# Branch C's gate projections in one block, and S5's output side some slots later, in a two-layer decoder step

## The diff under test

The eight gate projections of branch C become slots 24 to 31, and their tanh results are kept in a tile of their own (`th_c`); branch C's eight products follow after slot 31. The two halves of the output powers move from ahead of the layernorm and from slot 1 to slots 6 and 7, the phases from slot 2 to slot 8 with splits between their steps, the lag kernel from slot 3 to 10, the injection and states from 7 and 8 to 11 and 12, the output products from 12 and 14 to 16 and 18, the gated unit from 20 to 26. The loads of `drive` get room over other weights and no longer wait for the output powers; the store of the lag kernel stands behind them. One chunk is split earlier in layer 0, and a product of the initial states stands some splits later.

```diff
-SLOT_N = 24
+SLOT_N = 32
-ST_TRANS, ST_K, ST_U, ST_INJECT, ST_T, ST_Y, ST_Z, ST_GLU = 1, 3, 5, 7, 9, 12, 17, 20
+ST_TRANS, ST_POW, ST_TURNS, ST_K, ST_INJECT, ST_Y, ST_GLU = 1, 6, 8, 10, 11, 16, 26
...
-WO = upto(2, 7)
+GATE_C, BRANCH_C = 44, 44 + KD
+WO = BRANCH_C + KD // 2
+def ahead(s):
+    if s < 8:
+        return 14 + s
+    return upto((s - 8) // 8, s % 8) if s < 24 else GATE_C + s - 24 + 2
...
-                if key == ("gate", l, 0, 6):
+                if key == ("gate", l, 1, 4):
                     self.order += [k for k, _ in self.loads["whole"] if k[1] == l]
...
-        drive = sb("drive", [P, 2 * NST, NCH], where=pl_at)
+        drive = sb("drive", [P, 2 * NST, NCH], where=pl_at + 4 * PL["ws"])
...
+        th_c = sb("th_c", [P, KD, T], where=at[0])
...
                 pool.wait_ge(u_written, 16 * (l + 1))
-                pool.wait_ge(cpow_ready, 2 * (l + 1))
-                pool.wait_ge(bbar_ready, 4 * (l + 1))
+                pool.wait_ge(v_full, V.of[("mixed", l, H_A - 1)][1] + 1)
...
# ScalarE
+                    if k == 2:
+                        dst = th_c[:, m]
+                    else:
+                        dst = th[:, m % 2]
...
                 for m in range(KD):
-                    split(l, upto(2, m))
-                    gate(2, m)
+                    split(l, BRANCH_C + m // 2 + 2)
                     if m:
                         acc_high(m - 1)
...
# VectorE
+                split(0, 3)
...
-                output_powers(0, (9, 10))
                 split(l, 12)
...
                     for k in range(KB):
                         chain(dve.tensor_tensor_scan(lru_d[:, k], lru_a[:, k], lru_i[:, k], 0.0, ALU.mult, ALU.add))
+                        if k == 1:
+                            split(l, 20)
...
-                    if s == 1:
-                        output_powers(1, (16, 16))
-                    if s == 2 and l == 0:
-                        turns(lambda w: None)
+                    if s in (ST_POW, ST_POW + 1):
+                        output_powers(s - ST_POW, s)
+                    if s == ST_TURNS and l == 0:
+                        turns(lambda w: split(l, ahead(s) + w.bit_length() - 2))
                         router_low()
...
                 for m in range(KD):
-                    split(l, upto(2, m))
+                    split(l, BRANCH_C + m // 2 + 2)
                     branch(2, m)
...
# TensorE
                     else:
-                        step(l, (s - 8) // 8, s % 8, *((ya_hi, ya_lo) if s < 16 else (yb_hi, yb_lo)))
+                        project(("gate", l, (s - 8) // 8, s % 8))
+                    if 8 <= s < 24:
+                        branch(l, (s - 8) // 8, s % 8, *((ya_hi, ya_lo) if s < 16 else (yb_hi, yb_lo)))
...
                 for m in range(KD):
-                    step(l, 2, m, yc_hi, yc_lo)
+                    branch(l, 2, m, yc_hi, yc_lo)
```

More of the change, by code:

```diff
@@ L188, in layer @@
             self.split_chunk(("xb", l, m), ("a", a.n))
-        for s in range(NST):
+        for s in range(SLOT_N):
             if s < 8:
@@ L193, in layer @@
                 self.split_chunk(key, ("a", a.n))
+            elif s < 24:
+                self.gate(l, (s - 8) // 8, s % 8)
+                self.branch(l, (s - 8) // 8, s % 8)
             else:
-                self.step(l, 0, s - 8)
+                self.gate(l, 2, s - 24)
             if s == 3:
@@ L201, in layer @@
                     v.take(("mixed", l, h))
-        for m in range(KD):
-            self.step(l, 1, m)
-            if m == ST_GLU - 16:
+            if s == ST_GLU:
                 self.glu(l)
         for m in range(KD):
-            self.step(l, 2, m)
+            self.branch(l, 2, m)
         for m in range(KD):
@@ L230, in glu, with gate, branch @@
                 self.loads["whole"].append((("glu", l, m // 2), ("glu", l, m)))
-    def step(self, l, k, m):
+    def gate(self, l, k, m):
         self.a.take(("gate", l, k, m))
         self.split_chunk(("gate", l, k, m), ("a", self.a.n))
+    def branch(self, l, k, m):
         self.v.take(("branch", l, k, m))
@@ L300, in build @@
         pl = sb("pl", [P, NPL])
-        drive = sb("drive", [P, 2 * NST, NCH], where=pl_at)
+        drive = sb("drive", [P, 2 * NST, NCH], where=pl_at + 4 * PL["ws"])
+        assert PL["wx"] - PL["ws"] == 2 * NST * NCH
         bs_row = sb("bs_row", [P, DB])
@@ L739, in _ @@
                 pool.sem_inc(ends_read, 1)
+                pool.wait_ge(k_ready, l + 1)
+                if l == 0:
+                    pool.wait_ge(k_cleared, 16 * DEPTH)
+                pool.dma_start(k_dram[l, :, :, :, (LC - 1) * HG:].rearrange("g h k n -> (g h) k n"),
+                              kp[:, :, :, :].rearrange("p k j h -> p k (j h)")).then_inc(k_written, 16)
                 pool.wait_ge(k_written, 16 * (l + 1))
@@ L898, in gate @@
                 def gate(k, m):
-                    b, vq, _ = V.of[("branch", l, k, m)]
                     src = evac(("gate", l, k, m), P, T)
[L902 to L907, removed]
+                    if k == 2:
+                        dst = th_c[:, m]
+                    else:
+                        dst = th[:, m % 2]
+                        if m >= 2 or k:
+                            prev = ("branch", l, k, m - 2) if m >= 2 else ("branch", l, 0, m + 6)
+                            act.wait_ge(v_free, V.of[prev][1] + 1)
+                    act.activation(dst, src, ACT.Tanh, scale=0.5, bias=sm("b_gate", l, 8 * k + m, t=half))\
                         .then_inc(a_free, 1)
@@ L914, in _ @@
                 for s in range(SLOT_N):
-                    split(l, 14 + s if s < 8 else upto((s - 8) // 8, s % 8))
+                    split(l, ahead(s))
                     if s < 8:
@@ L939, in _ @@
                         act.activation(lru_d, lru_d, ACT.Sqrt).then_inc(dec_root, 1)
-                    if s > 8 and s % 2 and s < SLOT_N - 1:
-                        split(l, upto((s - 8) // 8, s % 8) + 1)
+                    if 8 < s < 23 and s % 2:
+                        split(l, ahead(s) + 1)
                     if s == ST_TRANS:
@@ L1346, in _ @@
                 h0r, h0i = (mat(k, 128).rearrange("p (s b) -> p s b", b=NSEQ) for k in ("h0_re", "h0_im"))
[L1347 to L1353, removed]
                 split(l, 5)
                 cs = [mat(k, 512).rearrange("p (s g h) -> p s g h", g=2, h=HG) for k in ("c_re", "c_im")]
-                for c in cs:
-                    chain(dve.tensor_tensor(c[:, :, 0], c[:, :, 0], c[:, :, 1], ALU.add))
-                    chain(dve.tensor_scalar(c[:, :, 1], c[:, :, 0], -1.0, 0.0, ALU.mult, ALU.add))
                 def powered(out, of, n0, j, between):
@@ L1383, in input_powers, with output_powers @@
                     dve.sem_inc(bpow_ready, 1)
-                def output_powers(h, chunks):
+                def output_powers(h, s):
                     half_ = slice(NST // 2 * h, NST // 2 * h + NST // 2)
@@ L1388, in output_powers @@
                         dve.wait_ge(k_cleared, 16 * DEPTH)
+                    if h == 0:
+                        for c in cs:
+                            chain(dve.tensor_tensor(c[:, :, 0], c[:, :, 0], c[:, :, 1], ALU.add))
+                            chain(dve.tensor_scalar(c[:, :, 1], c[:, :, 0], -1.0, 0.0, ALU.mult, ALU.add))
                     powered([cpow[:, c, half_] for c in range(2)], [c[:, half_, i] for i in range(2) for c in cs],
-                            l * NST + NST // 2 * h, LC + 1, lambda i: split(l, chunks[i]))
+                            l * NST + NST // 2 * h, LC + 1, lambda i: split(l, ahead(s) + i))
                     dve.sem_inc(cpow_ready, 1)
@@ L1405, in _ @@
                 split(l, 8)
+                ar, ai = (up[:, c, l * NST:l * NST + NST, LC:LC + 1].to_broadcast([P, NST, NSEQ]) for c in range(2))
+                chain(dve.tensor_tensor(ah0[:, 0], h0r, ar, ALU.mult))
+                chain(dve.tensor_tensor(ah_t[:, :, :], h0i, ai, ALU.mult))
+                chain(dve.tensor_tensor(ah0[:, 0], ah0[:, 0], ah_t[:, :, :], ALU.subtract))
+                chain(dve.tensor_tensor(ah0[:, 1], h0r, ai, ALU.mult))
+                chain(dve.tensor_tensor(ah_t[:, :, :], h0i, ar, ALU.mult))
+                chain(dve.tensor_tensor(ah0[:, 1], ah0[:, 1], ah_t[:, :, :], ALU.add))
                 dve.wait_ge(a_free, A.of[("va", l, 1, 2)][1] + 1)
@@ L1542, in branch @@
                     src = v_bank[b][:, 0:T]
-                    g = th[:, ((l * 3 + k) * 8 + m) % 2]
+                    g = th_c[:, m] if k == 2 else th[:, m % 2]
                     dve.wait_ge(v_full, q + 1)
@@ L1582, in _ @@
                         y_low(gbg, yb_hi[:, :, :], yb_lo[:, :, :], 2)
-                    if s >= 8:
+                    if 8 <= s < 24:
                         branch((s - 8) // 8, s % 8)
@@ L1947, in tiles_of, with branch @@
                 return [t[:, i] for i in range(n)]
-            def step(l, k, m, y_hi, y_lo):
-                project(("gate", l, k, m))
```

(1 more changed line is left out.)

## The computation

```python
def _mixer(h, ...):
    proj = h @ w_in
    ua, va, xb, gb, uc, gl = jnp.split(proj, [o1, o2, o3, o4, o5], axis=-1)
    va = _layernorm(jax.nn.gelu(va), a_ln_g, a_ln_b)
    ya = jax.nn.gelu(ua) * _chunk_spatial_gate(va, a_ws, a_bs)
    xc, conv_new = _causal_dwconv(xb, conv_buf, b_conv_w, b_conv_b)
    hs, h_last = _rg_lru(xc, lru_h, b_wa, b_ba, b_wx, b_bx, b_lam)
    yb = hs.astype(h.dtype) * jax.nn.gelu(gb)
    ys, s_re, s_im = _s5(uc, s5_re, s5_im, ...)
    z = jax.nn.gelu(ys)
    yc = z * jax.nn.sigmoid(z @ c_glu_w + c_glu_b)
    br = jnp.stack([ya, yb, yc], axis=2)
    p = jnp.einsum('ntkc,kcd->ntkd', br, w_branch)
    g = jax.nn.sigmoid(gl + b_gate).reshape(n, t, N_BRANCH, D_MODEL)
    out = jnp.sum(g * p, axis=2) @ w_out
```

## Baseline

| What | Value |
|---|---|
| median of 3 runs (lowest, highest) | 1413.99 us (1413.87, 1416.1) |
| span of the profiled execution | 1412.8 us |
| TensorE busy | 1285.1 us, 91% |
| VectorE busy | 989.9 us, 70% |
| ScalarE busy | 680.5 us, 48% |
| chain that ended last | TensorE 67%, VectorE 21%, issue 7%, ScalarE 3%, DMA 2% |
| `w_lo` split on VectorE (L1132) | 128 of them, mean 1223 ns |
| mixer of layer 0, of layer 1 | about 20 to 376 us, about 610 to 950 us |

### Profiler output for the unedited kernel

One profiled execution on the slowest core, in us unless ns is written; L12 is line 12 of the kernel. 1 busy time (PEld: TensorE's weight loads), 2 busy tenths in 40 slices (PEclk: granted clock), 3 DMA queues, 4 the chain that ended last, 5 costly groups with the idle time before them and its releaser, 6 DMA issues.

```text
span 1412.8 us, 22591 instructions
## 1 busy us (share of the span) xinstructions
PE 1285.1 (91%) x8942; PEld 1253.7 (89%) x8942; DVE 989.9 (70%) x1312; ACT 680.5 (48%) x782; POOL 64.4 (5%) x117
## 2 busy tenths in 40 slices
PE   4785789999999999879788999999999999999995
PEld 4774689999999999879687999999999999999995
DVE  6799952366655555478986236666988888898886
ACT  4355122344544233335532234456676767765763
POOL 2000400100100000000030020000000000000000
PEclk9897788999999999989998999989999999999998
DMA  6320582544645345223259164455987987997881
GB/s 221 109 90 31 117 183 67 161 143 150 223 154 190 106 148 183 86 90 128 71 115 186 61 161 143 144 217 206 335 328 278 339 339 264 342 341 292 318 327 53
DMA packets 47467, 262.78 MB, mean 186 GB/s; under 512 B 6048, under 2 KB 6624, under 8 KB 34832
## 3 DMA queue, kind: packets, MB, share of 16 engines
q1 hardware_dynamic: 42048, 243.55, 49.2%
q0 software_dynamic: 4752, 15.37, 5.7%
q10 hardware_dynamic: 576, 2.62, 0.5%
HBM read 255.89 MB, written 5.62 MB: 185 GB/s over the span
## 4 chain that ended last, share of the span: by engine, by line
PE 67%; DVE 21%; issue 7%; ACT 3%; DMA 2%; DVEq 0%; ACTq 0%; POOLq 0%
PE bank L1920 20%; PE bank L1921 19%; PE bank L1922 19%; DVE w_lo L1132 3%; DVE mw_lo L1138 2%; ACT mw_hi L798 1%; PE bank L2168 1%; DMA raw<-w_in_in 1%; PE bank L1911 1%; DVE x L1814 1%; PE bank L2041 1%; PE s_bank L2041 1%; DVE cross L1369 1%; DVE cross L1374 1%; ACT w_hi L791 1%
## 5 line engine op out<-in xcount | busy, mean ns | idle before, releaser
L1138 DVE TENSOR_TENSOR mw_lo<-mraw,mw_hi 128x2816 fp32r<-128x2816 f32 x96 | 295.9, 3088 | 41.2 <-ACT mw_hi L798 40.8
L1920 PE MATMUL bank<-hn_hi,w_hi 128*128 128x320 f32 x656 | 219.6, 335 | 52.6 <-DVE w_lo L1132 41.4
L798 ACT ACTIVATE mw_hi<-mraw 128x2816 fp32r<-128x2816 f32 x96 | 245.8, 2560 | 17.4 <-PE bank L1922 17.3
L1132 DVE TENSOR_TENSOR w_lo<-raw,w_hi 128x1024 fp32r<-128x1024 f32 x128 | 154.5, 1223 | 91.3 <-ACT w_hi L791 88.3
L1921 PE MATMUL bank<-hn_lo,w_hi 128*128 128x320 f32 x656 | 213.5, 325 | 0.0
L1922 PE MATMUL bank<-hn_hi,w_lo 128*128 128x320 f32 x656 | 212.6, 324 | 0.0
L1920 PEld LDWEIGHTS bank<-hn_hi,w_hi 128*128 128x128 f32 x656 | 133.1, 203 | 60.1 <-DVE w_lo L1132 45.7
L1920 PE MATMUL bank<-mw_hi,x_hi 128*128 128x352 f32 x512 | 168.1, 328 | 4.8 <-DVE x_lo L1755 3.1
L1922 PE MATMUL bank<-mw_hi,x_lo 128*128 128x352 f32 x512 | 165.1, 323 | 0.0
L1921 PE MATMUL bank<-mw_lo,x_hi 128*128 128x352 f32 x512 | 164.7, 322 | 0.0
L791 ACT ACTIVATE w_hi<-raw 128x1024 fp32r<-128x1024 f32 x128 | 132.8, 1051 | 55.3 <-PE bank L1922 36.9
(11 more groups left out here) (459 smaller groups left out, 2740.2 us busy)
## 6 DMA issues: line engine op xcount, KB each, us to landing
mraw<-w_moe_in SPq DMA_DIRECT2D x96, 1408.0 KB, 7.8
raw<-w_in_in SPq DMA_DIRECT2D x88, 512.0 KB, 4.0
uraw<-w_gu_in SPq DMA_DIRECT2D x44, 512.0 KB, 3.7
raw<-w_br_in SPq DMA_DIRECT2D x24, 512.0 KB, 4.3
uraw<-w_dn_in SPq DMA_DIRECT2D x16, 704.0 KB, 4.0
raw<-w_wo_in SPq DMA_DIRECT2D x16, 512.0 KB, 3.6
toep<-k_scratch POOLq DMA_DIRECT2D x16, 256.0 KB, 11.0
pl<-pl_in POOLq DMA_DIRECT2D x2, 1840.0 KB, 8.2
```

The costliest lines, as they stand in the source:

```text
L798: act.activation(mw_hi[c % MSPLIT][:, :], mraw[slot][:, :], ACT.Copy).then_inc(hi_ready, 1)
L1132: dve.tensor_tensor(w_lo[g % SPLIT][:, :], raw[slot][:, :], w_hi[g % SPLIT][:, :].bitcast(F32), ALU.subtract).then_inc(lo_ready, 1)
L1138: dve.tensor_tensor(mw_lo[c % MSPLIT][:, :], mraw[c % MRAW][:, :], mw_hi[c % MSPLIT][:, :].bitcast(F32), ALU.subtract).then_inc(lo_ready, 1)
L1920: pe.matmul(out, w_h[k], x_h[k], start=start and k == 0, stop=False)
```

## A guess before measuring

TensorE's waits were taken to end on VectorE's serial work ahead of branch A and on unsplit weight chunks. From 1414 us: 14 off for the layers, 2 for a better clock, 5 added for branch C, giving 1403 us, range 1392 to 1414.

## Measured

Run time went up by 0.95%.

| | median | ratio to the kernel before, 95% interval |
|---|---|---|
| before | 1415.05 us (1413.87 to 1419.8, 4 runs) | |
| after | 1428.6 us (1424.54 to 1433.09, 4 runs) | 1.0095 (1.0074 to 1.0116) |

The change makes the kernel about 0.95% slower, 13.6 us between the medians. The profiled execution of after has a span of 1431.4 us (its own time 1433.09 us is the longest of the four), the one of before 1412.8 us, so the traces differ by 18.6 us, 5 us more than the medians do.

What follows compares the result with a forecast made beforehand.

Steps and rivals of the forecast that it cites:

- Two blocks taken off VectorE's way: Layer 0, before branch A's low part: second half of output powers and phases leave; first product some 24 us earlier.
- The first half: First half of the output powers: stays ahead of branch A's low part, only behind the layernorm instead of before it.
- Most comes due again: Mixer after the early gain: moved work returns between products; 9 us kept in layer 0, 5 us in layer 1.
- 5 us of TensorE's own work: Kernel product and first injection, once done in idle time, now cost TensorE about 5 us.
- the 5 us of layer 1: Gain kept in layer 1's mixer, which has no phases: 5 us.
- The phases: Layer 0, now between products: two TensorE banks let only about 14 of their 20 us pass hidden.
- Branch C's products lose 2.5 us a layer: End of mixer: products without gates take VectorE about 2.1 us each against TensorE's 1.8; 5 us lost in all.
- The Toeplitz reads cost the same four slots later: Stretch of full DMA: should return four slots later at the same cost.
- The strongest way to slower: VectorE's states and phases between products, and Toeplitz loads, stall TensorE longer than the early gap gave back: 1419 us; slower 0.14.

## Review

### Why the prediction was wrong

It forecast 1403 us and a gain of 11; the kernel took 1428.6 us, 13.6 more than before.

**The main cause** is the late place of S5's output powers, two blocks of 8.2 us on VectorE in each layer. With both put back where they stood before, and all else of the change kept, the kernel took 1403.4 us: 25.2 us less, a ratio to the kernel before of 0.9898 instead of 1.0095. Each half put back alone gave 12.5 and 11.8 us. Early, they run while VectorE would wait for ScalarE's rounded weights: with the powers gone from there, it waited 11.2 us in each layer for them, and with the powers there, not at all. Late, they stand on either side of branch A's low part, where TensorE waits for VectorE's next split, low part or bank read: 9.2 us in each layer for the low part alone, and none with the powers early. That the kernel with the powers put back hits the forecast 1403 us is chance, since the forecast was for the powers late.

Point by point:

- *Two blocks taken off VectorE's way bring branch A's first product some 24 us earlier.* In layer 0 it started 20.4 us earlier, 18.0 of them between the transposes and that product. In layer 1, where only one block left, VectorE's work from the transposes to there fell by 8.6 us and its idle time rose by 7.5, so that the product came 1.1 us earlier behind them. The first half, which the prediction took to stay ahead of the low part at no cost, had moved out of idle time onto the path.
- *Most comes due again, and 9 us stay in layer 0, 5 in layer 1.* **This is the step that failed.** The prediction counted the phases (20 us, 14 of them hidden) and 5 us of TensorE's own work, but no cost for the second half of the output powers behind the low part, and none for the first half ahead of it. Its sum was loose besides: 24 less 6 less 5 leaves 13 us where it kept 9, and the 5 us of layer 1 have no working at all. From the transposes to the end of the output projection layer 0 took 11.5 us more and layer 1 9.5 us more. TensorE idled 7.3 and 5.0 us more, and was busy 4.2 and 4.5 us longer with the same matmuls, more of them at the lower clock; in layer 1 these stand where TensorE did not wait (last section), so they are not shown to be the powers' doing.
- *The phases.* Their place is worth little as long as the powers stand late: with them back in slot 2 the kernel took 1426.8 us, ratio 1.0064 (1.0042 to 1.0085). 14.9 us of waiting came back ahead of branch A, and went away between its products.
- *Branch C's products lose 2.5 us a layer.* The eight took 15.1 us in layer 0 where TensorE's share is 14.1, so 1.0; and with the gates ahead as the only change to the kernel before it took 1417.0 us, ratio 1.0004 (0.9992 to 1.0015), so nothing net.
- *The Toeplitz reads cost the same four slots later.* So it was, or a little better: in the stretches of full DMA TensorE worked 13.6 of 19 us in layer 0 and 15.8 of 19 in layer 1, before 14.5 of 20 in layer 1.
- *The strongest way to slower* was named as states and phases between products and the Toeplitz loads, at 1419 us. The place was right, between the products, but the work was another.

In these traces VectorE's work stands in the order of the program. The Trainium skill says in "Trainium Architecture — The Big Picture", section "Inside one NeuronCore", that each engine runs its own stream of instructions and meets the others only through semaphores. The trace agrees: with branch A's low part made ahead of the powers, TensorE still waited 6.18 us ahead of branch A's first product in layer 1, now for the split of the weights inside them, and the kernel took 1428.3 us.

Left open: which of the other moved pieces (lag kernel, states, output products, gated unit) gives the 12 us by which the kernel with the powers put back beats the kernel before. The earlier split in layer 0 is worth some 2 us: S5's transposes start at 67.3 to 68.6 us in the six kernels that have it and at 69.9 and 70.6 in the two that lack it. In the traces layer 1, which has no phases, gives 4.2 us of it and layer 0, from the transposes on, 5.1. The gates alone give nothing, and the phases' place was measured only with the powers late; the rest was not taken apart.

### What to carry to other kernels

Before a block is moved later on an engine that feeds another, read what that engine waits for at the block's old place. If it waits there for a third engine, the block was nearly free, and taking it away buys idle time, not time; a block at a place where the bound engine waits for its feeder costs most of its length (here 25 us for four blocks of 8.2). Count both ends of a move, and then count the splits and bank reads that queue behind the block, since lifting one of them past it only hands the wait to the next.

### What the runs showed of the hardware

A wait costs more than its length. Matmuls of after in layer 0, at branch A's first product and near the end of the projection behind it:

```profile
147.85 0.61 PE L1933 MATMUL bank<-ya_hi,w_hi 128*128 128x320 f32 x1 [9.17 <-DVE ya_lo L1571]
148.25 0.47 PE L1934 MATMUL bank<-ya_lo,w_hi 128*128 128x320 f32 x1
148.52 0.47 PE L1935 MATMUL bank<-ya_hi,w_lo 128*128 128x320 f32 x1
...
158.44 0.30 PE L1934 MATMUL bank<-hn_lo,w_hi 128*128 128x320 f32 x1
158.59 0.31 PE L1935 MATMUL bank<-hn_hi,w_lo 128*128 128x320 f32 x1
```

After 9.17 us of idle time the matmuls start 0.27 us apart, and later 0.15 us apart: the array at its lower level of 1.2 GHz, then at 2.4 GHz. The mean granted clock is 0.60 from 147.8 to 152.2 us and 0.96 from 158 to 160 us. The twelve matmuls of this product took 3.54 us, those of a product in a full stretch 1.92. The Trainium skill, "TensorE: Matmul & The Clock Gate", section "What's actually happening", has it that the clock passes at half or at full rate, by how busy TensorE has lately been. The trace agrees for the matmuls behind a wait.

The lower clock also stands where TensorE never idles. Windows over S5's output products (matmuls of 40 columns, with gate projections between and behind them): layer 1 of before, layer 0 and layer 1 of after (length, busy time of each engine, granted clock, DMA share, GB/s).

```profile
774.00:814.00 40.00, 40.00 (x339) 39.24 (x338) 8.94 (x10) 9.96 (x15) 2.18 (x4) 0.91 0.25 75
...
237.20:277.20 40.00, 40.00 (x328) 39.11 (x327) 10.05 (x14) 9.01 (x13) 0.73 (x2) 0.87 0.27 93
...
814.00:854.00 40.00, 40.00 (x305) 39.44 (x304) 8.94 (x11) 8.96 (x13) 0.61 (x2) 0.79 0.23 80
```

TensorE is busy for all 40 us, at 0.91, 0.87 and 0.79 of the full clock. Why the clock falls there no run shows. Of the 21 us that the two mixers lost in the traces, some 9 are matmuls that ran slower. About 4 of them are layer 0's; its output products ran at 0.87 in before too (206 to 246 us), so these 4 stand in the stretches with the longer waits. The other 5 are layer 1's, and the first and the last of these rows account for them (0.12 of the clock over 40 us, 4.8 us): no wait explains those.
